# Layer norm's weight and offset on rows by VectorE, Silu to bf16 in place, bf16 transposes

### What is the reference?

```python
def layer_norm(x, g, b):
    x32 = x.astype(jnp.float32)
    mu = jnp.mean(x32, axis=-1, keepdims=True)
    xc = x32 - mu
    var = jnp.mean(xc * xc, axis=-1, keepdims=True)
    y = xc * lax.rsqrt(var + LN_EPS) * g.astype(jnp.float32) + b.astype(jnp.float32)
    return y.astype(x.dtype)
...
    h = rms_norm(x, norm_g)
    proj = jnp.einsum('btd,de->bte', h, w_in)
    u, g_pool, v_a, v_b, g_conv = jnp.split(proj, ..., axis=-1)   # 5 x 512 channels
    # head group A: pooling over trailing windows, gated
    ...
    # head group B: convolution module
    v = v_a * jax.nn.sigmoid(v_b)
    c = causal_dwconv(v_ext, dw_w, dw_b)
    c = jax.nn.silu(layer_norm(c, ln_g, ln_b))
    c = jnp.einsum('btc,ce->bte', c, pw_w) + pw_b
    conv_out = jax.nn.silu(g_conv) * c
    # output projection and residual, then a final rms_norm
    y = x + jnp.einsum('bte,ed->btd', jnp.concatenate([pool_out, conv_out], axis=-1), w_out)
```

### Which lines change?

VectorE now applies the whole layer norm to the rows in two operations for a tile: (x - mean) * weight, and that times the root plus offset, with weight and offset broadcast to all partitions by two new loads. ScalarE applies Silu to the row and writes it as bf16 over the first half of the tile's own place in CO. TensorE transposes bf16 blocks, two blocks of columns into one PSUM bank, and ScalarE copies a bank of 1024 bf16 values out at a time (two copies for a quarter, where there were four activations). The statistics, and the new operations, of quarters 2 and 3 are spread over four tiles of the output. The 32 rows of the running streams go the old way.

```diff
     m.WOUT, z = at(z_win, "WOUT", (128, 8, 1024), BF16)
     m.PWW, z = at(z, "PWW", (128, 4, 512), BF16)
     m.DWB, z = at(z, "DWB", (128, 512), F32)
+    m.LNG, z = at(z, "LNG", (128, 512), F32)
     assert z <= z_win + 24 * 1024
     m.FGB, z = at(z_win + 24576, "FGB", (128, 1024), F32)
     z_vs = o
...
     z_u = o
     m.U, o = at(o, "U", (128, 4, NPH, UT), F32)
     m.CO, z = at(z_u, "CO", (128, NPH, 512), F32)
+    m.LNZ = m.CO.bitcast(BF16)[:]
     assert z <= o
     z_a = o
     m.XA = [None] * NXA
...
     m.V32T, o = at(o, "V32T", (128, 4, 32), F32)
     m.VH, o = at(o, "VH", (128, 4, 16, 2), BF16)
     m.XH, o = at(o, "XH", (64, 1024), F32)
+    m.LNB, z = at(o, "LNB", (128, 512), F32)
     m.HTH, o = at(o, "HTH", (128, 8, 64), BF16)
     m.US, o = at(o, "US", (128, 4, 2, 32), F32)
+    assert z <= o
     m.VS32, o = at(o, "VS32", (128, 4, 2, 48), F32)
     m.PLS, o = at(o, "PLS", (128, 4, 32), BF16)
     m.PMW, o = at(o, "PMW", (128, 4, 128), BF16)
...
         product(('gc', q, c), q, MGC + c)
     def ln_trans(q):
-        for c in range(4):
-            b = banks.take(pe, ('lt', q, c))
+        for hf in range(2):
+            b = banks.take(pe, ('lt', q, hf))
             for pq in range(4):
-                pe.wait_ge(s.at('cz', 4 * q + pq))
-                i = pe.e.transpose(out=m.PS[b][:, pq * 128:(pq + 1) * 128],
-                                   in_=m.CO[:, 4 * q + pq, c * 128:(c + 1) * 128], identity=m.ID32[:])
-            i.then_inc(*s.up('made', ('lt', q, c)))
+                pe.wait_ge(s.at('lnz', 4 * q + pq))
+                for c in range(2):
+                    i = pe.e.transpose(out=m.PSH[b][:, c * 512 + pq * 128:c * 512 + (pq + 1) * 128],
+                                       in_=m.LNZ[:, 4 * q + pq, (2 * hf + c) * 128:(2 * hf + c + 1) * 128],
+                                       identity=m.IDB[:])
+            i.then_inc(*s.up('made', ('lt', q, hf)))
     def ln_h():
         b = banks.take(pe, ('lnh',))
...
         for mm in range(4):
             b = banks.take(pe, ('pw', q, mm))
             for c in range(4):
-                pe.wait_ge(s.at('lnot', (q, c)))
+                pe.wait_ge(s.at('lnot', (q, c if q == 'h' else c // 2)))
                 i = pe.e.matmul(m.PS[b][:, 0:n], lhsT=m.PWW[:, c, mm * 128:(mm + 1) * 128], rhs=src[:, c, 0:n],
                                 start=c == 0, stop=c == 3)
             i.then_inc(*s.up('made', ('pw', q, mm)))
...
         act.e.activation(out=m.SGC[q % 2][:, c, :], in_=ps(name)[:], func=AF.Silu)._wait_ge(
             *s.at('made', name)).then_inc(*s.up('sgc', (q, c), bank=name))
-    def normalise(p):
-        act.wait_ge(s.at('rln', p // 4))
-        act.e.activation(out=m.CO[:, p, :], in_=m.CO[:, p, :], func=AF.Identity, scale=m.RLN[:, p:p + 1],
-                         bias=m.NMR[:, p:p + 1])._wait_ge(*s.at('nmr', p // 4)).then_inc(*s.up('cz', p))
+    def silu(p):
+        act.e.activation(out=m.LNZ[:, p, 0:512], in_=m.CO[:, p, :], func=AF.Silu)._wait_ge(
+            *s.at('affine', p)).then_inc(*s.up('lnz', p))
     def lnot(q):
-        for c in range(4):
-            name = ('lt', q, c)
-            act.e.activation(out=m.LNOT[:, c, :], in_=ps(name)[:], func=AF.Silu, scale=m.PP[:, 145 + c:146 + c],
-                             bias=m.PP[:, 149 + c:150 + c])._wait_ge(*s.at('made', name)).then_inc(
-                *s.up('lnot', (q, c), bank=name))
+        for hf in range(2):
+            name = ('lt', q, hf)
+            act.e.activation(out=m.LNOT[:, 2 * hf:2 * hf + 2, :], in_=r3(m.PSH[banks.of[name]], 2),
+                             func=AF.Copy)._wait_ge(*s.at('made', name)).then_inc(*s.up('lnot', (q, hf), bank=name))
     def square_out(p, last):
         y, n = residual_of(m, p)
...
     for c in range(4):
         gate_conv(0, c)
     for p in range(4):
-        normalise(p)
+        silu(p)
     act.wait_ge(s.at('wt', (6, 7)))
     act.wait_ge(s.at('rln', 'h'))
     act.wait_ge(s.at('vw1', 3))
...
         gate_conv(1, c)
     lnot(0)
     gate_conv(1, 3)
-    for p in (4, 5, 6):
-        normalise(p)
+    for p in range(4, 8):
+        silu(p)
     last = None
     for p in range(NPH - 4):
         q, pq = p // 4, p % 4
...
                 i.then_inc(*s.up('lnot', ('h', c), bank=('lth',)))
         if pq == 1:
             lnot(q + 1)
-        if pq == 0:
-            normalise(4 * (q + 1) + 3)
-        if q < 2 and pq >= 2:
-            normalise(4 * (q + 2) + pq - 2)
         if q < 2 and pq == 3:
-            normalise(4 * (q + 2) + 2)
+            silu(4 * (q + 2))
+            silu(4 * (q + 2) + 1)
+        if q > 0 and pq == 0:
+            silu(4 * (q + 1) + 2)
+            silu(4 * (q + 1) + 3)
         if p == 7:
             square_out('h', last)
             last = 'h'
...
         rs, nm = m.RLN[0:n, i:i + w], m.NMR[0:n, i:i + w]
         dve.e.tensor_scalar(out=rs, in0=m.MV[0:n, i:i + w, 1:2].rearrange("p a b -> p (a b)"), scalar1=EPS_LN,
                             scalar2=None, op0=ALU.add)._wait_ge(*s.at('mv', key)).then_inc(*s.up('var', key))
+        if key != 'h':
+            return
         dve.e.scalar_tensor_tensor(out=nm, in0=m.MV[0:n, i:i + w, 0:1].rearrange("p a b -> p (a b)"), scalar=-1.0, in1=rs,
                                    op0=ALU.mult, op1=ALU.mult)._wait_ge(*s.at('rln', key)).then_inc(*s.up('nmr', key))
-    def ln_stats(q):
+    def ln_stats(q, js=(0, 1, 2, 3)):
         dve.wait_ge(s.at('co', (7, 1)))
-        for p in range(4 * q, 4 * q + 4):
+        for p in (4 * q + j for j in js):
             dve.e.bn_stats(out=m.BNS[:, p, :], in_=m.CO[:, p, :]).then_inc(*s.up('bns', p))
-        for p in range(4 * q, 4 * q + 4):
+        for p in (4 * q + j for j in js):
             i = dve.e.bn_aggr(out=m.MV[:, p, :], in_=m.BNS[:, p, :])._wait_ge(*s.at('bns', p))
-        i.then_inc(*s.up('mv', q))
-        root(4 * q, 4, 128, q)
+        if js[-1] == 3:
+            i.then_inc(*s.up('mv', q))
+            root(4 * q, 4, 128, q)
+
+    def centre(p):
+
+        dve.wait_ge(s.at('lng'))
+        dve.e.scalar_tensor_tensor(out=m.CO[:, p, :], in0=m.CO[:, p, :], scalar=m.MV[:, p, 0:1], in1=m.LNG[:],
+                                   op0=ALU.subtract, op1=ALU.mult)._wait_ge(*s.at('mv', p // 4)).then_inc(
+            *s.up('centre', p))
+
+    def affine(p):
+
+        dve.wait_ge(s.at('lnb'))
+        dve.wait_ge(s.at('rln', p // 4))
+        dve.e.scalar_tensor_tensor(out=m.CO[:, p, :], in0=m.CO[:, p, :], scalar=m.RLN[:, p:p + 1], in1=m.LNB[:],
+                                   op0=ALU.mult, op1=ALU.add)._wait_ge(*s.at('centre', p)).then_inc(
+            *s.up('affine', p))
     def ln_h():
         dve.e.bn_stats(out=m.BNS[0:32, 16, :], in_=ps(('lnh',))[0:32, :])._wait_ge(*s.at('made', ('lnh',))).then_inc(
...
         conv(ch)
         gate_pool(ch % 4, 1 - ch // 4)
     ln_stats(0)
+    for p in range(4):
+        centre(p)
+    for p in range(4):
+        affine(p)
     ln_h()
     ln_stats(1)
+    for p in range(4, 8):
+        centre(p)
+    for p in range(4, 8):
+        affine(p)
     pointwise(0)
     last = None
     for p in range(NPH - 4):
...
             pointwise('h')
         if pq == 2:
             pointwise(q + 1)
-        if q < 2 and pq == 1:
-            ln_stats(q + 2)
+        if q < 2:
+            if pq < 2:
+                ln_stats(q + 2, (2 * pq, 2 * pq + 1))
+            else:
+                t = 4 * (q + 2) + 2 * pq - 4
+                centre(t)
+                centre(t + 1)
+                affine(t)
+                affine(t + 1)
         if p == 7:
             residual('h', 0)
             finish(last)
...
     for key in ('us', 'vs', 'u', 'v'):
         sp.wait_ge(s.at('state', key))
     sp.e.dma_start(out=m.st_d, in_=m.ST[:]).then_inc(*s.landed('states'))
+    sp.e.dma_start(out=m.LNG[:], in_=m.rows_d[0:1, 512:1024].partition_broadcast(128)).then_inc(*s.landed('lng'))
+    sp.e.dma_start(out=m.LNB[:], in_=m.rows_d[0:1, 1024:1536].partition_broadcast(128)).then_inc(*s.landed('lnb'))
     sp.wait_ge(s.at('made', ('gp', 3, 0)))
     sp.e.dma_start(out=m.FGB[:], in_=m.fg_d.partition_broadcast(128)).then_inc(*s.landed('fgb'))
     for p in range(4):
```

More of the change, by code:

```diff
@@ L138, in place @@
     m.ng_d = din("norm_g", (1, 1024))
-    m.rows_d = din("rows", (1, 512))
+    m.rows_d = din("rows", (1, 1536))
     m.wt_d = din("wtab", (NCHUNK, 128, 384))
@@ L1249, in sync_program @@
     sp.wait_ge(s.at('made', ('va', 3, 3)))
-    sp.e.dma_start(out=m.DWB[:], in_=m.rows_d[0:1, :].partition_broadcast(128)).then_inc(*s.landed('dwb'))
+    sp.e.dma_start(out=m.DWB[:], in_=m.rows_d[0:1, 0:512].partition_broadcast(128)).then_inc(*s.landed('dwb'))
     shuffle(3)
@@ L1382 @@
         norm_g=np.ascontiguousarray(np.asarray(inp['norm_g'], np.float32).reshape(1, 1024)),
-        rows=np.ascontiguousarray(np.stack([np.asarray(inp[n][0], np.float32) for n in ('dw_b',)])),
```

(1 more changed line is left out.)

### What did one profiled run look like?

How to read it: one execution, slowest core, us unless ns; L and a number is a source line. 1 busy time by engine, 2 the same in 40 slices (tenths; PEclk the granted TensorE clock), 3 DMA queues, 4 the chain that set the end, 5 groups by cost and what they waited for, 6 DMA issues and landing times.

```text
span 277.1 us, 4887 instructions; the slowest of 8 cores (275.0 to 277.1 us)
## 1 busy us (share of the span) xinstructions
PE 254.0 (92%) x1768; PEld 138.5 (50%) x1768; DVE 177.4 (64%) x288; ACT 153.0 (55%) x271; POOL 58.8 (21%) x106
## 2 busy tenths in 40 slices
PE   3368998799999999999999799999999999999991
PEld 1167447656544554444666454545544544454440
DVE  1444154366499999998986564357573755657883
ACT  0554448878822478743399826825706542363374
POOL 0428622455400020005100002102201210121231
PEclk9999999999999999999999999999999999999997
DMA  6999999500699863538796019131425443445235
GB/s 136 315 306 335 348 302 323 169 2 0 108 135 179 222 105 108 77 116 162 143 155 128 2 44 328 32 128 76 154 76 227 160 160 140 165 159 211 94 151 227
DMA packets 23097, 44.39 MB, mean 160 GB/s; under 512 B 9665, under 2 KB 13377, under 8 KB 22946
## 3 DMA queue, kind: packets, MB, share of 16 engines
q1 hardware_dynamic: 21298, 38.90, 44.8%
q0 software_dynamic: 1488, 4.85, 11.2%
q10 hardware_dynamic: 288, 0.33, 0.3%
HBM read 38.00 MB, written 10.93 MB: 177 GB/s over the span
## 4 chain that ended last, share of the span: by engine, by line
PE 81%; DMA 4%; ACT 4%; issue 3%; DVE 2%; POOL 2%; SPq 1%; ACTq 0%
PE PS L337 43%; PE PS L450 21%; PE PS L431 5%; DMA XA<-xp 4%; PE PS L391 4%; PE PS L403 3%; ACT HG L567 2%; DVE HG L788 2%; PE PS L328 2%; PE PS L346 1%; PE PS L378 1%; POOL STAT L1081 1%; POOL STAT L1086 1%; ACT HT L576 1%; PE PS L361 1%
## 5 line engine op out<-in xcount | busy, mean ns | idle before, releaser
L337 PE MATMUL PS<-HT,WIN 128*128 128x512 bf16 x576 | 130.3, 379 | 1.2 <-ACT U L581 0.9
L337 PEld LDWEIGHTS PS<-HT,WIN 128*128 128x128 bf16 x576 | 55.4, 98 | 64.7 <-issue 1.5
L631 ACT ACTIVATE JUNKB<-XR 128x1024 bf16<-128x1024 f32 x12 | 12.7, 1057 | 41.8 <-DVE XR L937 41.8
L596 ACT ACTIVATE WT<-WTAB,PP 128x384 bf16<-128x384 f32 x64 | 33.8, 604 | 3.0 <-DMA WTAB<-wtab 3.0
L937 DVE TENSOR_TENSOR XR<-PS,XR 128x512 f32<-128x512 f32 x32 | 22.0, 688 | 19.7 <-PE PS L450 19.6
L450 PE MATMUL PS<-WOUT,PL 128*128 128x512 bf16 x128 | 32.9, 379 | 0.0
L450 PE MATMUL PS<-WOUT,MIXC 128*128 128x512 bf16 x128 | 32.8, 379 | 0.0
L788 DVE SCALAR_TENSOR_TENSOR HG<-XA,STAT,GB 128x1024 bf16<-128x1024 f32 x16 | 21.3, 1331 | 17.4 <-POOL STAT L1081 17.1
L576 ACT ACTIVATE HT<-PS 128x1024 bf16<-128x1024 bf16 x16 | 16.3, 1023 | 14.6 <-PE PS L328 14.6
L1081 POOL TENSOR_TENSOR STAT<-STAT,NEGH 128x1 f32<-128x1 f32 (+2 forms) x34 | 19.6, 577 | 2.8
L450 PEld LDWEIGHTS PS<-WOUT,MIXC 128*128 128x128 bf16 x128 | 12.5, 98 | 15.1
(11 more groups left out here) (116 smaller groups left out, 313.3 us busy)
## 6 DMA issues: line engine op xcount, KB each, us to landing
XA<-xp SPq DMA_DIRECT2D x16, 512.0 KB, 15.4
XR<-xp SPq DMA_DIRECT2D x16, 512.0 KB, 3.4
STG<-w_in SPq DMA_DIRECT2D x12, 512.0 KB, 16.5
yp<-XR SPq DMA_DIRECT2D x12, 512.0 KB, 2.8
vdram<-VST SPq DMA_DIRECT2D x4, 520.0 KB, 4.2
VS<-vdram SPq DMA_DIRECT2D x4, 520.0 KB, 6.1
WIN<-w_in POOLq DMA_DIRECT2D x2, 1024.0 KB, 16.7
WOUT<-w_out POOLq DMA_DIRECT2D x1, 2048.0 KB, 19.0
```

The source lines that it names most:

```text
L337: i = pe.e.matmul(m.PS[b][:], lhsT=weights(blk, k), rhs=m.HT[:, q, k, :], start=k == 0, stop=k == 7)
L596: act.e.activation(out=m.WT[ch % 4][:, :, j * 16:(j + 1) * 16], in_=m.WTAB[i][:], func=AF.Copy, scale=m.PP[:, 13 + j:14 + j]).then_inc(*s. ...
L631: act.e.activation(out=m.JUNKB[0:n, :], in_=y, func=AF.Square, scale=1.0 / 32.0, accum_out=stat(m, p, 2, n))._wait_ge(*s.at('res', (p, 1)) ...
```

### How long did it take before?

| what | value |
|---|---|
| time, median of 3 runs | 279.1 us (278.07 to 279.61) |
| profiled execution: its time, its span | 278.24 us, 277.1 us (slowest core) |
| spans of the eight cores | 275.0 to 277.1 us |
| TensorE matmul busy | 254.0 us (92%) |
| VectorE busy | 177.4 us (64%) |
| ScalarE busy | 153.0 us (55%) |
| GpSimd busy | 58.8 us (21%) |
| chain that ended last, share of TensorE | 81% |

### Did it help?

The kernel now needs 0.52% more time.

The changed kernel takes 280.23 us (median), the kernel before 278.79 us in the same comparison: ratio 1.0052, 95% interval 1.0036 to 1.0067. It is slower by half a per cent, where 277.5 us (275.7 to 279.6) was forecast. An execution in which the cores of a die ran at a much lower clock (one of the 20 here, 319.82 us) counts in the medians of this document, but in none of its ratios and counts of cores.

A forecast was written before the change was run, and what follows sets the result against it. The prediction took TensorE's gapless stream from 172 us on as the bound. Four quarters save 3.8 us; quarter 0's is lost plus 1 us, three keep 2.8: -1.8 us, a little left for waits, giving 277.5 us, range 275.7 to 279.6.

The forecast's parts named there:

- the prediction's sum: Whole kernel: quarter 0's saving lost and 1 us more, the other three keep 2.8 us, in all -1.8 us.
- the first wait beyond quarter 0's saving: First output product: ends at 184.4 instead of 183.4 us, so quarter 0's saving is lost and 1 us more.
- the other three quarters: Transposes of quarters 1 to 3: their saving is kept, 2.8 us together.
- TensorE's stream is the limit: From 172 us on: TensorE alone, without gaps, sets the end; only shortening its stream or making it wait moves the time.
- the saving: Each quarter's sixteen transposes: bf16 takes about 0.9 us instead of 1.75 and 1.90, saving 0.85 to 1.0 us.
- ScalarE's lesser work lies off the path: ScalarE's work shrinks, but off the path that sets the end; no size given.
- the wait in front of the first output product: VectorE starts quarter 0's gate products at 181.3 instead of 179.3 us, so the first output product ends 1 us later.
- lag of VectorE during the output costs nothing: During the output: VectorE's 5 us more per quarter fit into idle time, and eight banks absorb its lag.
- The prediction's own counter-case: New operations of 0.75 us, lag holding residual sums and banks: TensorE waits 2 us later too; 281 us; slower 0.13.
- Its other half: In that counter-case, TensorE waits 2 us more before the first output product.

### Why was the prediction wrong?

**Main cause.** The change made the kernel 0.52% slower (280.23 for 278.79 us) because it put two waits into a stream of TensorE that had next to none: 2.21 us at the first output product, where VectorE begins the gate products only behind the new operations of quarter 1, and 2.00 us at quarter 3's transposes and pointwise product, which wait for ScalarE, which waits for VectorE. The first comes from the order of VectorE's new work alone; of the second, 1.02 us stood there with the bf16 transposes alone too (0.17 in the kernel before), and the rest came with VectorE's new work. The bf16 transposes gave back 0.85 to 0.9 us in each of four quarters. On the stretch from the last pool product to the last output product that leaves +0.58 us on every core with a steady clock (109.82 for 109.24 us). The first wait also let the granted clock fall behind it on one core or more in 17 of 19 executions, 1.68 us more on such a core (111.50 us), and the slowest core makes the time. With both waits taken away by order alone (quarter 0's gate products ahead of quarter 1's last new operations on VectorE; the Silu of tiles 14 and 15 and quarter 3's copies ahead of squares that wait for VectorE on ScalarE), the same work on the same engines, the two new loads included, took 274.96 us, 1.5% less than the kernel before.

In the terms of the prediction's sum: the first wait beyond quarter 0's saving was put at +1.0 us and cost +1.36; the other three quarters were put at -2.8 us and came to -0.91, -0.84 and +0.97. That is +0.58 us for -1.8. The fall of the clock, which comes on top, was not in the sum.

**Right: that TensorE's stream is the limit, and the saving.** The prediction read a chain of TensorE alone, and 0.85 to 1.0 us a quarter from the pace of bf16 matmuls. Measured: a quarter's transposes hold the stream for 0.89 us where they held it for 1.75. The Trainium skill ("TensorE: Matmul & The Clock Gate", section "Wait — 56ns, not 53.3ns?") gives 55.6 ns from start to start for matmuls of 128 columns at 2.4 GHz; this trace agrees, sixteen bf16 transposes in 0.89 us from the first one's start to the start of what follows.

**Wrong by a little: that ScalarE's lesser work lies off the path.** With the bf16 transposes alone, where ScalarE keeps its four activations for a quarter (2.78 us) in place of the change's two copies (1.90 us), quarter 0's pointwise product waits for them, and 0.35 us of the saving is lost there.

**Nearly right: the wait in front of the first output product.** It was forecast to cost quarter 0's saving and 1 us more; it cost that saving and 1.36 us more. The new operation was taken at 0.62 us in sequence, half of one on 1024 columns; four took 2.73 us, 0.66 us each in sequence (each 0.75 us long), and sixteen of them stand ahead of the gate products. A run that only put these gate products ahead of the last four new operations had no wait there and a stretch shorter by the 2.21 us.

**Wrong: that lag of VectorE during the output costs nothing.** The step was that VectorE's 5 us more per quarter fit into its idle time and eight banks absorb the lag, so that quarter 3 keeps its saving. In the timelines no write of TensorE waited for a bank, but VectorE's lag reached TensorE by another road: ScalarE's queue. ScalarE takes its work in the program's order here, and its Silu of tiles 14 and 15 and its copies of quarter 3 stand behind squares of tiles 8 and 9 that wait for VectorE's residual sums. The chain of waits of the changed kernel, core 3, from the end of quarter 2's pointwise product, shows the road (start, length, engine, tile, line; "..." stands for pieces left out; L923 is a new operation, L959 the residual sum, L635 the square, L1130 and L1118 the root, L966 the finish, L628 quarter 3's copies, L437 its pointwise product):

```profile
229.69 1.41 DVE CO L923 x2
...
243.46 0.68 DVE XR L959
...
244.17 1.16 ACT JUNKB L635 x2
...
245.40 0.23 POOL STAT L1130
...
245.71 0.58 POOL STAT L1118
...
246.31 0.04 DVE XR L966
246.34 1.17 issue
247.51 0.69 DVE XR L959
...
250.19 1.02 ACT LNOT L628
...
251.34 3.18 PE PS L437 x14
```

One tile's round of residual, square, root, finish and the next residual takes 4.05 us (243.46 to 247.51), more than the 3.45 us in which TensorE makes a tile's two output products where no gate product lies between them. In the kernel before, the same round ran there too, and its pointwise product of quarter 3 took 3.79 us where an undisturbed one takes 3.62: it was already 0.17 us late. The kernel before, core 3 (L937 is the residual sum, here of the 32 rows, L431 the pointwise product):

```profile
236.45 0.68 DVE L937 TENSOR_TENSOR XH<-PS,XH 32x512 f32<-32x512 f32 x1 [2.80 <-PE PS L450]
...
250.19 3.79 PE L431 MATMUL PS<-LNOT,PWW 128*128 128x512 bf16 x16
```

From the end of quarter 2's pointwise product to that of quarter 3 the kernel before took 24.58 us, the changed one 25.55, and the changed one with the Silu of tiles 14 and 15 and quarter 3's copies put ahead of those squares 23.55. In the kernel before VectorE sat idle for 2.80 us ahead of the output of the 32 rows; in the changed kernel the operations for tiles 14 and 15 stand there, and the first of these residual sums begins 1.3 us later against TensorE. So quarter 3 lost 0.97 us instead of gaining 0.9, the largest error of the sum. VectorE's new work made only about half of that wait. With the bf16 transposes alone, four activations of ScalarE in the place of two copies and nothing new on VectorE, that part took 24.57 us, and 23.55 once quarter 3's activations were put ahead of the square of tile 9: the shorter stream alone waits 1.02 us there (the stretch fell by 2.25 us, and by 3.27 with that move), and the change as a whole 2.00. The prediction's own counter-case had VectorE's lag hold up residual sums and banks for 2 us during the output: that came, 1.9 us against its sum, by way of ScalarE and not of the banks. Its other half, 2 us more at the first output product, came to 0.36.

**Not foreseen: the clock.** In the 4.15 us from 180.29 us on, TensorE was busy for 2.54 us. On core 4 the next 3.66 us were granted 0.54 of full speed on average, mostly 1.2 GHz, and the same instructions took 1.68 us longer; on core 3 the same wait left 2.4 GHz. Over all these runs, 60 of 304 core spans of kernels that keep this wait had a mean clock of 0.990 or below, and 2 of 192 of variants without it. The Trainium skill ("TensorE: Matmul & The Clock Gate", section "What's actually happening") says that the clock depends on how busy TensorE has been recently and that the phase in which the hardware watches this is not tied to the program; that one and the same wait hits only a part of the cores agrees with it. Of the 1.44 us, 0.58 is the waits' on every core. With the cores of low clock left out, the slowest of the others spans 278.35 us on average over the 19 executions, and 279.20 with them: so up to 0.85 us is the clock's.

### What carries over to other kernels?

Before an engine "with slack" is given more work, look for the places where its program order puts that work ahead of something that the bound engine needs soon, and also follow its results into the queues of the other engines: here ScalarE's order carried VectorE's lag to TensorE. Moves of order alone, with no work removed, were worth 4.2 us of the stretch. A stream without gaps says nothing about how near the next limit is: look how long before its use each input is ready (0.17 us too late, here, in one of four places), since a saving ends there.

### What did the runs show of the hardware?

A GpSimd operation on one column, 0.22 us long as a rule, took 1.46 us where it began beside two of VectorE's new operations, and ended with them. On each of the eight cores one took that long. The changed kernel, core 4 (L1130 is the GpSimd operation):

```profile
237.24 1.41 DVE L931 SCALAR_TENSOR_TENSOR CO<-CO,RLN,LNB 128x512 f32<-128x512 f32 x2
237.27 1.46 POOL L1130 TENSOR_SCALAR STAT<-STAT 128x1 f32<-128x1 f32 x1 [9.35 <-ACT JUNKB L635]
```

In the kernel before the longest of these took 0.24 us. The Trainium skill ("SBUF — State Buffer", section "SBUF: two separate sides") says that a VectorE operation with two inputs in SBUF and a GpSimd operation that reads SBUF exclude each other; the trace agrees. Here it was little: VectorE's finish waited for it for 0.18 us.
